# Prompt scores in row groups, sample queries by copies, and the narrow projected row stored as two token halves

### What is the reference?

```python
def mix_inputs(h, pos, lp):
    z = h @ lp['w_in']
    q, k, v, r, a, qa, kva, kpe = jnp.split(z, SPLIT_POINTS, axis=-1)   # a: 16 wide, kpe: 32 wide
    ...
    gate_pre = (a @ lp['w_gla_a2'] + lp['b_gla_a']).astype(jnp.float32)
    ...
    qf = (rms_norm(qa, lp['g_mla_qa']) @ lp['w_mla_qb']).reshape(B, T, MLA_HEADS, MLA_NOPE + MLA_ROPE)
    qn = rms_norm(qf[..., :MLA_NOPE], lp['g_q_nope'])                    # 8 heads x 64
    qp = rope(rms_norm(qf[..., MLA_NOPE:], lp['g_q_rope']), pos)         # 8 heads x 32
    ckv = rms_norm(kva, lp['g_mla_kva'])
    kp = rope(rms_norm(kpe, lp['g_k_rope'])[:, :, None, :], pos)[:, :, 0]
    ...

def mla_scores(qn, qp, kn, kp):
    s = jnp.einsum('bthd,bshd->bhts', qn, kn) + jnp.einsum('bthd,bsd->bhts', qp, kp)
    return s.astype(jnp.float32) * MLA_SCALE

# GLA output: o_inter + o_intra per head; then
x = x + mix_output(o_gla, r, o_mla, lp)
mk, mv = memory_kv(mem, lp)                                              # keys and values of 256 memory tokens
x = x + cross_attend(rms_norm(x, lp['g_x']), mk, mv, lp)
x = x + ffn(rms_norm(x, lp['g_ff']), lp)
```

### What does the change do?

The narrow row is stored as two token halves: features of the first 260 tokens on partitions 0 to 47, of the last 260 on 64 to 111. Gates, sums of squares and rotary keys of the two halves then take their rows from different row groups. The scores are regrouped: each bank takes its rotary part from one matmul on 32 partitions, and its other part from two matmuls on 64 partitions that each write 64 of its rows; the order of the heads in the banks changes with that. The zero-padded query blocks, the constant `spread` (256 KB) and the `qps` matmuls go; the sample rotary queries are four copies on ScalarE. The GLA output takes two heads in one matmul with the state. The `kprep`/`kprot` matmuls are issued name by name and not half by half.

```diff
...
 C_ITEMS = (("ident", P), ("ones", P), ("eps", 1), ("pcol", 1), ("p32", 1), ("blk64", P), ("blk32", P), ("rot", P),
-           ("rep", P), ("rotrep", P), ("spread", 4 * P), ("scan", NK), ("cos", NK), ("sin", NK),
+           ("rep", P), ("rotrep", P), ("scan", NK), ("cos", NK), ("sin", NK),
            ("causal", TP), ("rows", 4), ("own", M), ("new", NQ), ("fold", NQ))
...
     f += [("kxT", t) for t in range(4)] + [("hk", n) for n in range(4)]
-    f += [(n, c) for c in range(2) for n in ("kprep", "kprot")]
+    f += [(n, c) for n in ("kprep", "kprot") for c in range(2)]
     f += ["qass"] + [("kn", j, c) for j in range(PAIRS) for c in range(2)]
...
     f += [("s", j) for j in range(PAIRS)]
-    f += ["qabs", "qps", "memss", "gss", ("xk", 0), ("xk", 1), "mrt", ("xkss", 0), ("xkss", 1)]
+    f += ["qabs", "memss", "gss", ("xk", 0), ("xk", 1), "mrt", ("xkss", 0), ("xkss", 1)]
     f += [("pT", j) for j in range(PAIRS)] + ["scn"]
...
         x_own, x_turned = sb("x_own", D, rows=M), view(roots, 0, KD, M)
-        kpa = sb("kpa", NK, rows=64)
+        kpa = sb("kpa", HALF)
 
...
         q_turn = view(sb("q_turn", 4 * M), 0, 2, 2, M)
-        qn_pairs = view(sb("qn_pairs", PAIRS * P), 0, PAIRS, P)
-        qr_pairs = view(sb("qr_pairs", PAIRS * P), 0, 2, 2, P)
+        qr_rows = sb("qr_rows", P)
         qn_new = view(sb("qn_new", PAIRS * 2 * TS), 0, PAIRS, 2 * TS)
...
 
+        def score_place(hd):
+
+            return 2 * (hd // 4) + hd % 2, hd % 4 // 2
+
+        def kp_rows(c, n=ROPE):
+
+            return slice(64 * c, 64 * c + n)
+
+        def root_rows(name):
+            if isinstance(name, tuple) and name[0] == "kp":
+                return kp_rows(name[1])
+            return slice(0, P)
+
         def root_tiles(name):
...
                 c = name[1]
-                n = 32 if name[0] == "kp" else P
-                return roots[0:n, cols(c)], roots[0:n, NK + c * HALF:NK + (c + 1) * HALF]
+                r = root_rows(name)
+                return roots[r, cols(c)], roots[r, NK + c * HALF:NK + (c + 1) * HALF]
             if isinstance(name, tuple) and name[0] == "kn":
...
             sp.dma_start(cst[:, C_FIRST:C_END], dram["consts"][:, C_FIRST:C_END]).then_inc(S("const_in"), 16)
-            sp.dma_start(w_a2[32:48, :], dram["w_a2"]).then_inc(S("const_in"), 16)
+            for c in range(2):
+                sp.dma_start(w_a2[kp_rows(c, NKPA).start + ROPE:kp_rows(c, NKPA).stop, :], dram["w_a2"]).then_inc(
+                    S("const_in"), 16)
             sp.dma_start(page_sb[:, :], dram["pages"].broadcast_to([P, NPG])).then_inc(S("page_in"), 16)
...
 
-            def summed(key, lhsT, parts, cols_out):
+            def summed(key, lhsT, parts, cols_out, at=0):
 
...
                 for n, part in enumerate(parts):
-                    ins = mm(o[0:lhsT.shape[1], 0:cols_out], lhsT, part, start=(n == 0), stop=(n == len(parts) - 1))
+                    ins = mm(o[at:at + lhsT.shape[1], 0:cols_out], lhsT, part, start=(n == 0), stop=(n == len(parts) - 1))
                 return filled(ins, key)
...
                 taken(pe, ("kpa", c))
-            pe.wait_ge(S("const_in"), 32)
+            pe.wait_ge(S("const_in"), 48)
             for p in range(2):
...
                     o = reopen(pe, ("gate", p, c))
-                    filled(mm(o[:, 0:HALF], w_a2[32:48, p * P:(p + 1) * P], kpa[32:48, cols(c)], start=True, stop=True),
+                    r = slice(64 * c + ROPE, 64 * c + NKPA)
+                    filled(mm(o[:, 0:HALF], w_a2[r, p * P:(p + 1) * P], kpa[r, :], start=True, stop=True),
                            ("gate", p, c))
...
             own_tiles("zq", [W["Q"] + j for j in range(2)], own, KD)
-            pe.wait_ge(S("sqkp"), 1)
+            pe.wait_ge(S("sqkp"), 2)
             for c in range(2):
-                summed(("kpss", c), ones[0:ROPE, 0:ROPE], [sqkp[0:ROPE, cols(c)]], HALF)
+                summed(("kpss", c), ones[kp_rows(c), 0:ROPE], [sqkp[kp_rows(c), 0:HALF]], HALF, 64 * c)
             pe.wait_ge(S("sqkv"), 1)
...
                 filled(ins, ("hk", n))
-            pe.wait_ge(S("kpn"), 1)
-            for c in range(2):
-                for name, w in (("kprep", "rep"), ("kprot", "rotrep")):
-                    summed((name, c), const(w, ROPE), [kp_tmp[0:ROPE, 0, cols(c)]], HALF)
+            pe.wait_ge(S("kpn"), 2)
+            for name, w in (("kprep", "rep"), ("kprot", "rotrep")):
+                for c in range(2):
+                    summed((name, c), const(w)[kp_rows(c), :], [kp_tmp[kp_rows(c), 0, 0:HALF]], HALF)
             pe.wait_ge(S("sq_own"), 1)
...
             for hd in range(GH):
-                p, at = hd // 2, hd * M
-                mm(o[:, at:at + M], v_own[0:M, hd * DV:(hd + 1) * DV], att[0:M, hd, :], start=True, stop=False,
-                   skip_group_check=True)
-                mm(o[:, at:at + OWN], S0[:, p, :], q_st[:, p, hd % 2, 0:OWN], start=False, stop=False,
-                   skip_group_check=True)
-                ins = mm(o[:, at + OWN:at + M], Ss[:, p, :], q_st[:, p, hd % 2, OWN:M], start=False, stop=True,
+                mm(o[:, hd * M:(hd + 1) * M], v_own[0:M, hd * DV:(hd + 1) * DV], att[0:M, hd, :], start=(hd == 0),
+                   stop=False, skip_group_check=True)
+            for p in range(2):
+                two = o[:, 2 * p * M:2 * (p + 1) * M].rearrange("p (e t) -> p e t", e=2)
+                mm(two[:, :, 0:OWN], S0[:, p, :], q_st[:, p, :, 0:OWN], start=False, stop=False, skip_group_check=True)
+                ins = mm(two[:, :, OWN:M], Ss[:, p, :], q_st[:, p, :, OWN:M], start=False, stop=True,
                          skip_group_check=True)
...
             pe.wait_ge(S("kp4"), 2)
-            pe.wait_ge(S("q_pairs"), 6)
-            for j in range(PAIRS):
-                o = reopen(pe, ("s", j))
-                mm(o[:, :], qn_pairs[:, j, :], knT[:, j, 0:TP], start=True, stop=False)
-                filled(mm(o[:, :], qr_pairs[:, j // 2, j % 2, :], kp4[:, 0:TP], start=False, stop=True), ("s", j))
+            pe.wait_ge(S("q_rows"), 4)
+            scores = [reopen(pe, ("s", b)) for b in range(PAIRS)]
+            for b in range(PAIRS):
+                r = slice(32 * b, 32 * b + 32)
+                mm(scores[b][:, :], qr_rows[r, :], kp4[r, 0:TP], start=True, stop=True, skip_group_check=True)
+            for m in range(2):
+                for half in range(2):
+                    for e in range(2):
+                        b, r = 2 * m + e, slice(DK * e, DK * (e + 1))
+                        ins = mm(scores[b][OWN * half:OWN * (half + 1), :], qn[r, 2 * m + half, 0:OWN],
+                                 knT[r, 2 * m + half, 0:TP], start=False, stop=True, skip_group_check=True)
+                        if half:
+                            filled(ins, ("s", b))
 
             pe.wait_ge(S("kT_in"), 16)
+            pe.wait_ge(S("qn_new"), 2)
             o = reopen(pe, "qabs")
...
             filled(ins, "qabs")
-            o = reopen(pe, "qps")
-            for hd in range(MH):
-                i, q = hd // 4, hd % 4
-                ins = mm(o[:, hd * TS:(hd + 1) * TS], cst[:, C["spread"] + q * P:C["spread"] + (q + 1) * P],
-                         qr[:, i, OWN:M], start=True, stop=True)
-            filled(ins, "qps")
 
...
 
-            taken(pe, "qps")
+            pe.wait_ge(S("qr_new"), 4)
             o = reopen(pe, "scn")
...
                 for j in range(PAIRS):
-                    taken(pe, ("pT", j))
                     for e in range(2):
                         hd = 2 * j + e
+                        b, half = score_place(hd)
+                        taken(pe, ("pT", b))
                         for t in range(4):
                             ins = mm(o[MV * e:MV * (e + 1), j * OWN:(j + 1) * OWN], vtok[:, t, hd * MV:(hd + 1) * MV],
-                                     probT[:, j, t * P + e * OWN:t * P + (e + 1) * OWN], start=(t == 0), stop=(t == 3))
+                                     probT[:, b, t * P + half * OWN:t * P + (half + 1) * OWN], start=(t == 0),
+                                     stop=(t == 3))
                 filled(ins, "po")
...
                 r, (key, n) = root_tiles(name)[1], SUMS[name]
-                o = full(act, key)
-                link(A(r, o[0:r.shape[0], 0:r.shape[1]], ACT.Ln, bias=eps[0:r.shape[0], :], scale=1.0 / n))
+                o, rows = full(act, key), root_rows(name)
+                link(A(r, o[rows, 0:r.shape[1]], ACT.Ln, bias=eps[rows, :], scale=1.0 / n))
                 A(r, r, ACT.Exp, scale=-0.5).then_inc(S("root"), 1)
...
                 taken(act, ("kpa", c))
-            A(sqkp[0:ROPE, :], kpa[0:ROPE, :], ACT.Square).then_inc(S("sqkp"), 1)
+            for c in range(2):
+                A(sqkp[kp_rows(c), 0:HALF], kpa[kp_rows(c), :], ACT.Square).then_inc(S("sqkp"), 1)
 
...
                 freed(A(kx_rows[0:m, t, :], o[0:m, 0:2 * P], ACT.Copy, scale=stat[0:m, 8 + t:9 + t]), ("kxT", t))
-            act.wait_ge(S("kpn"), 1)
```

(48 more changed lines are left out.)

### What does the profiler show before the change?

The page is one execution under the profiler, slowest core; times in us unless marked ns, Lnnn a source line. Parts: engine busy times, 40 slices in busy tenths (PEclk is TensorE's granted clock), DMA queues, the critical chain, the costliest instruction groups (busy, mean ns, idle before and its releaser), DMA issues.

```text
span 368.0 us, 4760 instructions; the slowest of 8 cores (358.6 to 368.0 us)
## 1 busy us (share of the span) xinstructions
PE 338.0 (92%) x1732; PEld 236.4 (64%) x1732; DVE 229.6 (62%) x396; ACT 177.0 (48%) x298; POOL 97.2 (26%) x98
## 2 busy tenths in 40 slices
PE   1799998999999999998999879678889999999996
PEld 0288888889549758867887544335646666666653
DVE  0851065443896698357897751223059999998875
ACT  2334016323751117055665330644168888877762
POOL 3000001741083140006665224443332413200000
PEclk9999999999999786999899989998599999999999
DMA  7999359537308800512202989840069999999981
GB/s 166 334 341 317 106 156 273 190 103 210 111 2 254 275 15 2 171 57 74 66 1 90 350 265 341 297 150 0 7 230 291 324 327 341 341 337 319 319 307 34
DMA packets 20323, 72.62 MB, mean 197 GB/s; under 512 B 2788, under 2 KB 3204, under 8 KB 19916
## 3 DMA queue, kind: packets, MB, share of 16 engines
q1 hardware_dynamic: 18428, 66.33, 55.5%
q0 software_dynamic: 1872, 5.98, 5.4%
HBM read 71.54 MB, written 0.77 MB: 197 GB/s over the span
## 4 chain that ended last, share of the span: by engine, by line
PE 71%; DVE 13%; DMA 6%; ACT 5%; issue 3%; POOL 1%; SPq 0%; DVEq 0%; ACTq 0%
PE bank L827 13%; PE bank L812 12%; PE bank L514 8%; PE bank L525 4%; PE bank L722 4%; DMA x_rows<-in_ring_w 4%; PE bank L580 4%; PE bank L499 4%; PE bank L742 3%; DMA hT<-in_x_t 2%; PE bank L595 2%; DVE ss_pg L1483 2%; PE bank L634 2%; PE bank L614 2%; DVE hT_low L1441 1%
## 5 line engine op out<-in xcount | busy, mean ns | idle before, releaser
L514 PE MATMUL bank<-hT,weight_ring 128*128 128x260 f32 (+1 forms) x160 | 36.0, 418 | 10.3 <-DVE hT L1254 10.3
L514 PEld LDWEIGHTS bank<-hT,weight_ring 128*128 128x128 f32 (+1 forms) x160 | 26.0, 183 | 19.6 <-DVE hT L1254 9.1
L976 ACT CAST w_high<-weight_ring 128x1024 fp32r<-128x1024 f32 x32 | 33.3, 1048 | 8.6 <-PE bank L812 6.4
L1601 POOL DMA_INDIRECT early<-in_page_t,rows_ix x16 | 16.4, 1025 | 64.9 <-PE bank L570 59.8
L827 PE MATMUL bank<-w_high,act_high 128*72 128x512 f32 x72 | 28.8, 400 | 4.4 <-DVE act_low L1541 2.4
L1241 DVE TENSOR_TENSOR ring_low<-weight_ring,w_high 128x1024 fp32r<-128x1024 f32 x24 | 30.7, 1302 | 3.4 <-ACT w_high L976 3.1
L1241 DVE TENSOR_TENSOR hT_low<-hT,w_high 128x1024 fp32r<-128x1024 f32 x23 | 28.9, 1281 | 3.0 <-ACT w_high L976 2.7
L827 PE MATMUL bank<-w_high,act_low 128*72 128x512 f32 x72 | 28.4, 395 | 0.0
L1241 DVE TENSOR_TENSOR rows_low<-x_rows,w_high 128x1024 fp32r<-128x1024 f32 x20 | 26.0, 1326 | 2.7 <-ACT w_high L976 2.6
L976 ACT CAST w_high<-hT 128x1024 fp32r<-128x1024 f32 x24 | 24.9, 1049 | 5.7 <-PE bank L812 3.2
L976 ACT CAST w_high<-x_rows 128x1024 fp32r<-128x1024 f32 x24 | 25.0, 1049 | 5.6 <-DMA x_rows<-in_ring_w 2.6
(11 more groups left out here) (347 smaller groups left out, 677.3 us busy)
## 6 DMA issues: line engine op xcount, KB each, us to landing
weight_ring<-in_ring_w SPq DMA_DIRECT2D x56, 512.0 KB, 8.3
hT<-in_ring_w SPq DMA_DIRECT2D x24, 512.0 KB, 9.0
x_rows<-in_ring_w SPq DMA_DIRECT2D x24, 512.0 KB, 8.7
x_rows<-in_x_rows SPq DMA_DIRECT2D x4, 512.0 KB, 17.6
w_xv<-in_w_xv SPq DMA_DIRECT2D x4, 512.0 KB, 10.3
cst<-in_consts SPq DMA_DIRECT2D x1, 1715.0 KB, 14.0
hT<-in_x_t SPq DMA_DIRECT2D x3, 520.0 KB, 8.5
w_kvb<-in_w_kvb SPq DMA_DIRECT2D x1, 1024.0 KB, 22.3
```

Of the source, the lines that this page charges most:

```text
L514: ins = mm(o[c][at[c]:at[c] + m, 0:HALF], w[:, k, :], hT[:, k, cols(c)], start=(k == 0), stop=(k == KD - 1))
L976: nc.scalar.copy(w_high[:, m % HIGHS, :], slots[s]).then_inc(S("w_high"), 1)
L1601: pool.indirect_dma_start(dst, None, dram[table], bass.IndirectOffsetOnAxis(ap=index, axis=0)).then_inc(S(sem), 16)
```

### How long did it take before?

| | |
|---|---|
| time, median of 3 runs | 379.58 us (377.85 to 380.12) |
| profiled execution, its own time | 369.87 us |
| its span, slowest core | 368.0 us (cores: 358.6 to 368.0) |
| PE busy | 338.0 us, 92% |
| PEld busy | 236.4 us, 64% |
| DVE busy | 229.6 us, 62% |
| ACT busy | 177.0 us, 48% |
| POOL busy | 97.2 us, 26% |
| chain that ended last, by engine | PE 71%, DVE 13%, DMA 6%, ACT 5% |
| mean granted TensorE clock, slowest core | 0.951 |

### What was expected?

TensorE was taken as the limit up to the memory keys; savings of 2.7 + 2.7 + 0.9 + 0.8 + 0.8, about 8 us, less losses at VectorE and ScalarE, leave 6 us: 373.5 us, between 369.5 and 379.

### Did it help?

Change in run time: -1.2%.

The changed kernel takes 374.48 us, the kernel before 378.66 us (medians of ten runs each). The ratio is 0.9877, with a 95% interval of 0.9832 to 0.9922: 1.2% or some 4.7 us faster. Measured again later, together with the experiments, it was 363.75 against 368.96 us, ratio 0.9871 (0.9825 to 0.9917). Ratios are taken over the runs alone in which neither die ran slow, so they differ a little from the quotients of the medians.

A forecast was written before the change was run, and what follows sets the result against it.

The forecast's parts named there:

- the limit up to the memory keys: From the two-head outputs to the memory keys TensorE runs without a gap, so time taken off it should move the rest.
- TensorE's work ahead of the memory keys: Sum of all savings on TensorE before the memory keys: 2.7 + 2.7 + 0.9 + 0.8 + 0.8, about 8 us.
- The narrow row: Gate matmuls as two pairs save 0.9 us; rotary keys and their sums of squares about as much again, summed as 0.8.
- The two-head outputs: Fewer weight loads in the two-head outputs on TensorE save 0.8 us.
- Do row groups overlap?: Matmuls in different row groups overlap; if not at all, scores cost four matmuls more and the gain is about 2 us.
- The scores: Prompt scores on TensorE become the work of about five full matmuls in place of eight, saving 2.5 to 3 us.
- Copying the sample queries: Copying the sample rotary queries by matmul on TensorE goes entirely: 2.8 us in the profile, 2.7 in the sum.
- VectorE would cap the gain: Memory features' gains, ready at 134.1 us, limit the keys' start; VectorE's idle 6.22 us before the second key bank caps again.
- let the memory keys start up to 9 us earlier: Memory keys start at most 7 us earlier unless VectorE moves too, which it does by some 2 us.
- eight small copies: On ScalarE, eight small copies in place of five cost up to 1 us.
- The way to the other side: Sparse row-group matmuls leave the memory keys at 1.2 GHz, some 12 us more, about 385 us; slower by over 1%: 0.07.

### Why was the prediction right, and where its sizes were off?

The forecast was 373.5 us, 6 us less than before, because TensorE was taken to be the limit up to the memory keys. Measured: 374.48 us, a ratio of 0.9877, 4.7 us less; 4.8 us less by the ratio of the later measurement (0.9871, 363.75 against 368.96 us). Direction and mechanism held; several terms of the sum did not, and that their errors partly cancelled is luck. TensorE's work ahead of the memory keys was done not 8 but 10.6 us sooner (128.1 in place of 138.7 us, medians of the cores), and more of it was lost on the way than forecast.

**The main cause.** The gain is the earlier start of the memory keys (138.7 to 130.9 us, 7.8 us, medians of the cores). The keys run partly at the lower clock and end 5.9 us earlier (153.1 to 147.2 us); VectorE's own work leaves 5.2 us of it at the page matmuls (157.8 to 152.6 us), and that reaches the last matmul (361.5 to 356.1 us). It is carried by the narrow row in two halves and by fewer and cheaper matmuls around the scores, hardly by the row-tiled scores: with them undone, and all else as changed, the kernel still had a ratio of 0.9885 (0.9779 to 0.9991) against 0.9871, and its page matmuls started only 0.8 us later.

**The narrow row.** Gates, sums of squares and rotary keys in pairs were put at 1.7 us together. The narrow row alone made the two-head outputs start 2.3 us earlier and the time fall by 2.1 us (0.9944). The gates went from 2.0 to 1.1 us busy, as counted (0.9); the rotary keys (2.0 to 1.1 us) and their sums of squares (1.1 to 0.6 us) gave 1.4 us, where 0.8 had been counted. The two-head outputs had been put at 0.8 us: from their start to that of the scores, 3.9 us became 2.8.

**Do row groups overlap?** Yes. Four matmuls on 32 rows each took 1.07 us, where four full ones take 3.43 (4 x 0.86): 3.2 times. Eight on 64 rows and 64 columns took 1.88 us in place of 6.86: 3.6 times, so column halves overlapped there too. "TensorE: Matmul & The Clock Gate" of the Trainium skill, "Measured speedup vs the span model", has 3.07 times for four row groups of 32; the trace agrees.

**The scores.** This term was too small: a gain of 2.5 to 3 us was counted, from "about five full matmuls in place of eight" and a discount for the clock. The gain on TensorE was 4.0 us at full clock (6.95 to 2.95 us). The count did not reckon with column halves that overlap. The kernel before had besides a stretch at the lower clock between the scores and the keys on most cores (13.0 us from one to the other in the median, 11.5 on the two cores that stayed at full clock), which the changed kernel did not have during its scores.

**Copying the sample queries.** Counted at 2.7 us; at full clock it was 1.78 us (136.31 to 138.09 us on core 0 of the kernel before). The row of 2.8 us came from the slowest core, whose granted clock had a mean of 0.65 while it copied (136.8 to 139.5 us). The same core showed 6.22 us of idle VectorE before the second key bank; in the later trace of the kernel before, six of the eight cores showed 0.64 to 3.39 us. Terms read from that core were too big on both sides of the sum.

**What is not kept.** That VectorE would cap the gain was right, and it did so twice; but the forecast, which let the memory keys start up to 9 us earlier, had no cap that bit, while they started 7.8 us earlier with TensorE standing still. On core 0: first, the gains of the memory features, 8 operations of VectorE, end 3.75 us earlier than before (they start at 127.70 in place of 131.45 us), TensorE is ready sooner, and it waits 2.77 us, as it does on every core. Then VectorE reaches the key banks only at 146.97 us, 3.1 us earlier than before: the 3.75 us less 0.67 us that it waits longer for ScalarE (1.60 in place of 0.93 us), which now makes eight small copies in 2.0 us in place of five in 1.3. This loss had been put at up to 1 us, which held.

**What the sum left out.** Behind the 2.77 us of standing still, the memory keys took 15.46 to 17.06 us on the eight cores; with the scores undone there was no wait ahead of them, the clock stayed at 1.00 and they took 13.98 us on all eight. On core 0 the granted clock was 0.57 and 0.58 for 4 us. Whether the wait alone did this is not shown: the kernel with its scores undone lacks the packed matmuls as well as the wait, and the kernel before, which has neither, still took 15.3 to 15.5 us for its keys on four of eight cores. In the medians the two kernels compare so: the row-tiled scores made TensorE ready for the keys 4.4 us sooner (128.1 against 132.5 us), 2.8 us of that went into the wait and 2.2 us into the lower clock, and the keys ended 0.7 us later (147.2 against 146.5 us). Yet the page matmuls started 0.8 us sooner. What decides there is when VectorE takes up the key banks (the PSUM banks with the memory keys), 147.0 against 147.8 us. Its gains are ready at 130.8 in place of 131.7 us, 0.5 us of it since its copies of the queries take 1.3 us in place of 1.8 (core 0), the rest since the two-head outputs happened to start 0.3 us earlier in that trace. TensorE had the second bank ready by then, or during the work on the first, on seven of eight cores, and so neither its saving in the scores nor its loss of clock in the keys reached the page matmuls. Put into the kernel before alone, the row-tiled scores were worth 2.4 us (0.9934), since there TensorE was 4.4 us behind VectorE (gains ready at 134.3, keys at 138.7 us); with all else changed it was 0.9 us behind (131.7, 132.5).

**Does the stage reach the end?** With the memory keys held back by 5.1 us, the ratio rose by 1%, 3.6 us, and the last matmul ended 2.8 us later. What is won or lost there passes to the end in good part; the share is not settled, as the intervals allow a rise of 1 to 6 us.

**The way to the other side** was a low clock through the memory keys, about 385 us. In the first trace of the changed kernel the keys did take 18.10 us at a mean of 0.77, but the whole program ran there at 0.89. In its later trace it had 0.960 to 0.966, where the kernel before had 0.949 to 0.967, and the keys' extra 1.5 to 3.1 us are all that the lower level cost in them. In the first trace the stretch behind the keys, from 148.3 to 153.7 us, had a mean of 0.81 while TensorE was busy all the time; in the later trace the clock from 148 to 153 us was 1.00 on all eight cores, at the same work. "TensorE: Matmul & The Clock Gate" of the Trainium skill, "Part 1: The HAM clock gate", tells of a peak-current limiter at 13/16 of the clock, which is 0.8125; the first trace agrees with that level. No run here shows what set it off.

What stays open: how the 2.2 us between the narrow row alone (0.9944) and all but the scores (0.9885) divide between the two-head outputs, the sample copies and the 256 KB of constants that need not be loaded. No run had one of them alone, and the intervals of the two ratios overlap. Open too is what brings the clock down in the memory keys, and whether the packed matmuls have a part in it, as the forecast feared: with the packed scores alone in the kernel before, three of eight cores ran their keys at full clock (14.05 us), the other five took 15.3 to 16.5.

### What carries over to other kernels?

Before speeding up the engine that looks saturated, find what it will meet next: here another engine's operations turned 4.4 us saved on TensorE into 0.8 us at the stage that followed. Small matmuls on separate row groups, and on column halves as well, are well worth packing when the result is wanted at once. Read the terms of a sum from a core at full clock: the slowest core has stretches at the lower level, and its rows overstate both the costs and the slack. And look at all cores before giving a wait a price: the keys of core 0 lost 1.5 us, those of the median core 2.2 and those of one core 3.1.

### What did the runs show of the hardware that was not expected?

Eight float32 score matmuls on 64 rows and 64 columns, four to an array, took 1.88 us, which needs overlap of row groups and of column halves at once. Column halves overlapped with all 128 rows in use as well: in the kernel before, 16 matmuls of 256 columns that take the halves in turn (L859, full clock) took 3.61 us, while 16 of the 32 full ones of the memory keys take 6.99 (half of 13.98). Behind a wait of TensorE of 2.77 us the granted clock had a mean of 0.57 in the 2 us in which work resumed and 0.58 in the next 2 (core 0), and all eight cores lost 1.5 to 3.1 us in the matmuls that followed; but the clock also stood at the lower level where TensorE had no gap, as on the slowest core of the kernel before, where the first three score matmuls took 1.9 to 2.1 us in place of 1.02. And the same kernel, the changed one, took 363.75 us in one measurement and 374.48 us in another, with clocks of 0.96 and 0.89, while the ratio to the kernel before moved by only 0.0006.
